# Turn of y's first a-half one output-projection part earlier, row of y's norms twelve matmuls later

## The chip, the cores and the metric

The kernel runs on all 8 cores of one Trainium2 chip. Each core works on 256 of the 2048 positions (two tiles of 128 tokens) and on the tile ahead of them, and exchanges nothing with the others. The metric is the device time of the slowest core in microseconds, the median of the runs of a kernel; lower is better.

## What is computed

One decoder layer: a mixer with three head groups whose normalised outputs go through one output projection, and then a SwiGLU feed-forward. The lines that matter here (cut):

```python
merged = jnp.concatenate([rms_norm(attn_out, out_norm_attn),
                          rms_norm(conv_out, out_norm_conv),
                          rms_norm(mem_out, out_norm_mem)], axis=-1)
x = x + merged @ w_out                                   # called y below
yn = rms_norm(x, norm_ffn)
x = x + (jax.nn.silu(yn @ w_gate) * (yn @ w_up)) @ w_down   # hidden 2816
```

Every product is made to float32 accuracy from three float32r matmuls on a high and a low part of each operand (lines 214 to 216 in one helper, high x high, low x high, high x low).

## The kernel before

**Engines.** Each engine has its own list of instructions, written out by hand and run in order; they meet only in semaphores. PE (TensorE) makes the matmuls and the turns (transposes of 128x128 blocks, line 510). ACT makes the high parts of the weights (line 1004) and of y, takes banks out of PSUM, squares, takes logarithm and exponential for the norms. DVE makes the low parts (1379 for weights), adds the parts of the output projection into y. POOL refines each reciprocal root by a Newton step (221 to 224). SP issues the loads of the weight pieces.

**The place of the change** is where the mixer ends and the feed-forward begins, at about 112 to 129 us.

- `out_mem(t, n)` is the last of the three parts of the output projection, "with memory": for tile t and half n of the 1024 columns, 6 matmuls of 512 columns into a bank named mem{t}{n}. Their order is (0,0), (1,0), (0,1), (1,1). DVE's `add("mem", t, n, ..)` (line 1544) scales that bank by the norm and adds it to y, and with that y's tile t, half n is complete. DVE's order of these: mem00, an attention part, mem10, mem01, then the low parts of y's a-half, then mem11.
- `turn_y(t, b)` waits for the add of mem{t}{b} and turns the half: four 128x128 blocks into one bank. Half b = 0 is the a-half, so the banks are y0a, y1a, y0b, y1b.
- ACT's `high_y` (1156, four instructions a bank) rounds such a bank, DVE's `low_y` (1551, four a bank) takes the remainder and counts each block. ACT runs y0a, y1a, then piece 15's high part, y0b, the squares of y's tile 0, y1b, the squares of tile 1.
- `gate_up(0, half, which, k)` is 12 matmuls of 256 columns of the first pair of hidden blocks, on y before its norm: the norm's factor is multiplied in afterwards. "G" and "U" are gate and up, k the block. The first one waits block by block for y1a's low parts.
- `y_rstd_row()` (line 770) spreads the norms of the 256 tokens over all partitions: two matmuls of ones with a diagonal, which DVE makes (1558) once POOL has refined the root. ACT takes the row out (1163); the scaling of gate and up (DVE 1574, 1579) and the normalising of y (1598), with which all later pairs work, come after it.

After that the first pair's second half, the second pair, `first_down` and the loop over the pairs 2 to 10 follow, in which gate and up work on normalised y (`gate_up_part`, first at 148.51 us).

```python
def turn_y(t, b):
    U[f"mem{t}{b}"].wait_read(pe)
    use = U[f"y{t}{'ab'[b]}"]
    use.wait_free(pe)
    turn(use, 4 * b, m.y[:, t, :])
```

Of the kernel before, what the change touches and what calls it, by code (L numbers as in the profile page):

```python
# [56 lines left out]
def gu_piece(p, part):  # L57

    return FIRST_GU + 2 * p + part if p < 2 else FIRST_GU + 5 + 3 * (p - 2) + 2 * part
# [152 lines left out]
def three_passes(pe, out, sh, sl, mh, ml, start, stop):  # L212

    pe.matmul(out, sh, mh, start=start, stop=False)  # L214
    pe.matmul(out, sh, ml, start=False, stop=False)  # L215
    return pe.matmul(out, sl, mh, start=False, stop=stop)  # L216
# [96 lines left out]
def build(nc, d, out):  # L313
    with ExitStack() as ctx:
# [4 lines left out]
        U = {}  # L319
# [64 lines left out]
        def wait_split(engine, i):  # L384

            engine.wait_ge(s.low_ready, highs_after(i))
# [23 lines left out]
        def weights(a, i):  # L410
            return a[:, i % SPLIT_SLOTS, :]
# [4 lines left out]
        def own(slot):  # L416
            return slice(slot * P, (slot + 1) * P)
# [27 lines left out]
        with nc.Block() as block:  # L445
# [55 lines left out]
            def _(pe):  # L501
# [5 lines left out]
                def turn(use, at, of):  # L507

                    for c in range(4):
                        last = pe.transpose(use[:, c * P:(c + 1) * P], of[:, (at + c) * P:(at + c + 1) * P], m.ident[:, :])  # L510
                    last.then_inc(use.filled, 1)
# [182 lines left out]
                def mean_squares(name, chunks, mean, tiles):  # L694

                    if name in FOLDED:
                        pe.wait_ge(s.mix_folded, FOLDED.index(name) + 1)
                    else:
                        pe.wait_ge(s.mix_squared, mix(name))
                    use = U[f"stat_{name}"]  # L700
                    use.wait_free(pe)
                    for k, t in enumerate(tiles):
                        for c in chunks:
                            last = pe.matmul(use[:, k:k + 1], m.msq[:, c, own(t)], m.cols[:, mean:mean + 1],  # L704
                                             start=(c == chunks[0]), stop=(c == chunks[-1]))
                    last.then_inc(use.filled, 1)

                def out_part(group, t, n, i, chunks, at):

                    use = U[f"{group}{t}{n}"]  # L710
                    use.wait_free(pe)
                    for k, c in enumerate(chunks):
                        w = slice(at + k * (PIECE // len(chunks)), at + k * (PIECE // len(chunks)) + BANK)
                        done = three_passes(pe, use[:, :], m.mh[:, c, own(t)], m.ml[:, c, own(t)],
                                            weights(m.wh, i)[:, w], weights(m.wl, i)[:, w], k == 0, k == len(chunks) - 1)
                    done.then_inc(use.filled, 1)
# [14 lines left out]
                def out_mem(t, n):  # L731
                    if t == 0:
                        wait_split(pe, OUT_MEM)
                    U[f"mpv{t}"].wait_read(pe)
                    out_part("mem", t, n, OUT_MEM, (6, 7), n * BANK)
# [8 lines that stand above are left out]
                def gate_up(p, half, which, k):  # L744

                    i = gu_piece(p, half)
                    use = U[f"{which}{p}"]
                    if which == "G" and k == 0:
                        wait_split(pe, i)
                    if half == 0 and k == 0:  # L750
                        use.wait_free(pe)
                    for c in range(4):
                        if p == 0 and which == "G" and k == 0:
                            pe.wait_ge(s.yl_ready, 4 * SPLIT_Y.index("y1" + "ab"[half]) + c + 1)
                        at = c * BANK + 2 * P * "GU".index(which) + k * P
                        done = three_passes(pe, use[:, k * TOK:(k + 1) * TOK], weights(m.wh, i)[:, at:at + P], weights(m.wl, i)[:, at:at + P],
                                            m.yh[:, 4 * half + c, :], m.yl[:, 4 * half + c, :],
                                            half == 0 and k == 0 and c == 0, half == 1 and k == 1 and c == 3)
                    if half == 1 and k == 1:
                        done.then_inc(use.filled, 1)  # L760
                    elif which == "U" and k == 1:
                        done.then_inc(s.piece_used, 1)

                def y_rstd_row():

                    pe.wait_ge(s.ydiag_ready, 1)
                    use = U["ry"]
                    use.wait_free(pe)
                    for t in range(T):
                        last = pe.matmul(use[:, own(t)], m.ones[:, :], m.ydiag[:, t, :], start=True, stop=True)  # L770
                    last.then_inc(use.filled, 1)
# [178 lines left out]
                out_mem(0, 0)  # L950
                mean_squares("mem1", (6, 7), MEAN_C, (1,))
                out_mem(1, 0)
                out_mem(0, 1)
                turn_y(0, 0)
                turn_y(1, 0)
                out_mem(1, 1)
                turn_y(0, 1)
# [4 lines left out]
                gate_up(0, 0, "U", 1)  # L962
                gate_up(0, 1, "G", 0)
                gate_up(0, 1, "G", 1)
                y_rstd_row()
                gate_up(0, 1, "U", 0)
                gate_up(0, 1, "U", 1)
                for half in range(2):
                    for which in "GU":
# [985 lines left out]
```

## Time and profile before

| | us |
|---|---|
| median of 3 runs (304.72 to 305.00) | 304.97 |
| the profiled execution | 305.71 |
| its span on the slowest core, core 4 | 303.7 |
| spans of the eight cores | 301.7 to 303.7 |
| PE busy on core 4 | 295.8 (97%) |
| DVE / ACT / POOL busy | 248.3 / 196.2 / 24.0 |

The granted clock of TensorE is 0.999 or 1.000 of full speed on all cores. The span runs from the first to the last instruction; the profiled execution's time is 2.0 us above it. Starts and durations below are of core 4, in us from the start of its span. Matmuls overlap, so a duration of one is longer than the distance to the next, and that distance is what a matmul costs in a row of them.

### The profile page before, as it was taken

How to read it: one execution, taken by the hardware profiler on the slowest of the kernel's cores; microseconds unless marked ns; L12 is line 12 of the kernel's file. 1: busy time of each engine (PE TensorE's matmuls, PEld its weight loads, DVE VectorE, ACT ScalarE, POOL GpSimd, SP SyncE). 2: the span in 40 equal slices, each digit the busy share in tenths (PEclk: the TensorE clock that was granted, in tenths of full speed). 3: DMA queues.
4: the chain of work that ended last, by engine and by line, in shares of the span. 5: the costliest groups of instructions: out<-in, count | busy, mean ns of one | idle time of the engine just before them, and what ended most of it. 6: DMA issues, size and time to landing. Idle time of an engine off the chain costs nothing.

```text
span 303.7 us, 5145 instructions; the slowest of 8 cores (301.7 to 303.7 us)
## 1 busy us (share of the span) xinstructions
PE 295.8 (97%) x1992; PEld 264.4 (87%) x1992; DVE 248.3 (82%) x349; ACT 196.2 (65%) x327; POOL 24.0 (8%) x67
## 2 busy tenths in 40 slices
PE   7899999999999999999999999999999999999995
PEld 7678887899776788999899999999999999999994
DVE  0686884989888488899996797989979797979994
ACT  1467989796998868798534737373655565564630
POOL 1000152005212130200000000000000000000000
PEclk9999999999999999999999999999999999999999
DMA  6999996475004339732547191928474564830003
GB/s 107 289 323 320 342 339 231 137 219 200 2 1 159 121 138 285 271 140 69 209 136 278 45 324 55 291 119 242 176 217 200 173 244 139 277 140 0 0 3 138
DMA packets 8664, 53.90 MB, mean 177 GB/s; under 512 B 1088, under 2 KB 1216, under 8 KB 2880
## 3 DMA queue, kind: packets, MB, share of 16 engines
q1 hardware_dynamic: 8640, 53.57, 53.4%
q8 instruction: 16, 0.26, 0.3%
q14 instruction: 8, 0.07, 0.1%
HBM read 52.52 MB, written 1.05 MB: 176 GB/s over the span
## 4 chain that ended last, share of the span: by engine, by line
PE 92%; DMA 3%; DVE 2%; ACT 1%; POOL 1%; issue 0%; SPq 0%; POOLq 0%; ACTq 0%
PE bank L214 26%; PE bank L215 26%; PE bank L216 26%; DMA weights_raw<-in_pieces 3%; PE bank L652 2%; PE bank L663 2%; PE bank L510 2%; PE bank L544 2%; PE bank L540 1%; PE bank L542 1%; PE bank L677 1%; DVE y_low L1551 1%; ACT y_high L1156 1%; PE bank L690 1%; POOL log_y L221 1%; PE bank L704 0%
## 5 line engine op out<-in xcount | busy, mean ns | idle before, releaser
L214 PE MATMUL bank<-y_normed_high,weights_high 128*128 128x256 f32 x288 | 81.1, 281 | 0.0
L215 PE MATMUL bank<-y_normed_low,weights_high 128*128 128x256 f32 x288 | 81.0, 281 | 0.0
L216 PE MATMUL bank<-y_normed_high,weights_low 128*128 128x256 f32 x288 | 81.0, 281 | 0.0
L1379 DVE TENSOR_TENSOR weights_low<-weights_raw,weights_high 128x2048 fp32r<-128x2048 f32 (+1 forms) x34 | 73.0, 2146 | 9.5 <-ACT weights_high L1004 9.5
L1004 ACT ACTIVATE weights_high<-weights_raw 128x2048 fp32r<-128x2048 f32 (+1 forms) x34 | 60.9, 1797 | 2.8 <-DMA weights_raw<-in_pieces 1.8
L215 PEld LDWEIGHTS bank<-y_normed_low,weights_high 128*128 128x128 f32 x288 | 54.4, 189 | 0.8
L214 PEld LDWEIGHTS bank<-y_normed_high,weights_high 128*128 128x128 f32 x288 | 54.3, 189 | 0.8
L216 PEld LDWEIGHTS bank<-y_normed_high,weights_low 128*128 128x128 f32 x288 | 54.3, 189 | 0.0
L1187 ACT ACTIVATE gate_and_up<-bank 128x256 f32<-128x256 f32 x18 | 6.9, 384 | 48.0 <-PE bank L216 48.0
L1611 DVE TENSOR_TENSOR w_sums_low<-w_sums,w_sums_high 128x2048 fp32r<-128x2048 f32 (+2 forms) x10 | 20.8, 2078 | 9.6 <-ACT w_sums_high L1212 9.6
L1379 DVE TENSOR_TENSOR weights_low<-weights_raw_more,weights_high 128x2048 fp32r<-128x2048 f32 x10 | 22.9, 2287 | 0.0
L1004 ACT ACTIVATE weights_high<-weights_raw_more 128x2048 fp32r<-128x2048 f32 x10 | 19.1, 1912 | 0.0
L214 PE MATMUL bank<-y_high,weights_high 128*128 128x256 f32 x64 | 18.3, 285 | 0.5 <-DVE y_low L1551 0.5
L215 PE MATMUL bank<-y_low,weights_high 128*128 128x256 f32 x64 | 18.0, 282 | 0.0
L216 PE MATMUL bank<-y_high,weights_low 128*128 128x256 f32 x64 | 18.0, 281 | 0.0
L1212 ACT ACTIVATE w_sums_high<-w_sums 128x2048 fp32r<-128x2048 f32 (+2 forms) x10 | 17.4, 1740 | 0.0
L1194 ACT ACTIVATE hid_high<-hidden 128x512 fp32r<-128x512 f32 x10 | 6.3, 633 | 16.7 <-DVE hidden L1592 13.0
L1396 DVE TENSOR_TENSOR mem_kv<-bank,cols 128x512 f32<-128x512 f32 x10 | 6.6, 687 | 10.6 <-PE bank L510 10.6
L214 PE MATMUL bank<-x_high,weights_high 128*128 128x258 f32 (+1 forms) x48 | 14.1, 293 | 0.0
L215 PE MATMUL bank<-x_low,weights_high 128*128 128x258 f32 (+1 forms) x48 | 13.6, 284 | 0.0
L214 PE MATMUL bank<-weights_high,mix_high 128*128 128x512 f32 x32 | 13.6, 424 | 0.0
L216 PE MATMUL bank<-x_high,weights_low 128*128 128x258 f32 (+1 forms) x48 | 13.5, 282 | 0.0
(259 smaller groups left out, 683.1 us busy)
## 6 DMA issues: line engine op xcount, KB each, us to landing
weights_raw<-in_pieces SPq DMA_DIRECT2D x34, 1024.0 KB, 10.0
weights_raw_more<-in_pieces SPq DMA_DIRECT2D x10, 1024.0 KB, 9.8
weights_raw<-in_pieces SPq DMA_DIRECT2D x4, 512.0 KB, 11.7
mask<-in_masks SPq DMA_DIRECT2D x1, 1536.0 KB, 18.2
x_then_y<-in_x SPq DMA_DIRECT2D x2, 512.0 KB, 8.3
mem_rows<-in_mem SPq DMA_DIRECT2D x2, 512.0 KB, 16.4
out<-x_then_y SPq DMA_DIRECT2D x4, 256.0 KB, 2.1
halo_rows<-in_x SPq DMA_DIRECT2D x1, 512.0 KB, 11.7
```

The source lines that it names most:

```text
L214: pe.matmul(out, sh, mh, start=start, stop=False)
L215: pe.matmul(out, sh, ml, start=False, stop=False)
L216: return pe.matmul(out, sl, mh, start=False, stop=stop)
L510: last = pe.transpose(use[:, c * P:(c + 1) * P], of[:, (at + c) * P:(at + c + 1) * P], m.ident[:, :])
L544: done = pe.matmul(out, sh, ml, start=False, stop=(i == 1 and c == 3))
L1004: act.activation(rounded, rows, ACT.Copy).then_inc(s.high_ready, 1)
L1187: act.activation(m.sg[:, k, :], use[:, 0:TOK], ACT.Silu)
L1194: act.activation(m.hh[:, p % 2, :, :], m.hid[:, :, :], ACT.Copy).then_inc(s.hh_ready, 1)
L1212: act.activation(m.wsh[:, part, :], m.ws[:, part, :], ACT.Copy).then_inc(s.wsh_ready, 1)
L1379: dve.tensor_tensor(raw_and(m.wl, i)[1], rows, rounded, ALU.subtract).then_inc(s.low_ready, 1)
L1396: dve.tensor_tensor(m.kv[:, b, :].rearrange("p (c q) -> p c q", c=4), use[:, :].rearrange("p (c q) -> p c q", c=4), by, ALU.mult).then_inc ...
L1611: dve.tensor_tensor(m.wsl[:, part, :], m.ws[:, part, :], m.wsh[:, part, :], ALU.subtract).then_inc(s.wsl_ready, 1)
```

## The change

PE's list alone changes, in two places; the number of instructions, their operands and all waits stay. The moved instructions keep their waits, so these now stand elsewhere.

```diff
                 out_mem(0, 0)
                 mean_squares("mem1", (6, 7), MEAN_C, (1,))
                 out_mem(1, 0)
+                turn_y(0, 0)
                 out_mem(0, 1)
-                turn_y(0, 0)
                 turn_y(1, 0)
                 out_mem(1, 1)
                 turn_y(0, 1)
@@
                 gate_up(0, 1, "G", 0)
                 gate_up(0, 1, "G", 1)
+                gate_up(0, 1, "U", 0)
                 y_rstd_row()
-                gate_up(0, 1, "U", 0)
                 gate_up(0, 1, "U", 1)
```

On PE, at the third part of the output projection with memory (out_mem(0, 1), bank 7), before; bank 0 and bank 2 are y0a and y1a, emptied6 is DVE's add of mem00:

```order
L214 MATMUL bank7<-weights_high,mix_high 128x512 [waits emptied7,emptied2,low_ready]
L215 MATMUL bank7<-weights_low,mix_high 128x512
L216 MATMUL bank7<-weights_high,mix_low 128x512
L214 MATMUL bank7<-weights_high,mix_high 128x512
L215 MATMUL bank7<-weights_low,mix_high 128x512
L216 MATMUL bank7<-weights_high,mix_low 128x512
L510 MATMUL bank0<-ident,x_then_y 128x128 [waits emptied0,emptied6]
L510 MATMUL bank0<-ident,x_then_y 128x128 x3
L510 MATMUL bank2<-ident,x_then_y 128x128 [waits emptied2,emptied4]
L510 MATMUL bank2<-ident,x_then_y 128x128 x3
```

And the same place with the change:

```order
L510 MATMUL bank0<-ident,x_then_y 128x128 [waits emptied0,emptied6]
L510 MATMUL bank0<-ident,x_then_y 128x128 x3
L214 MATMUL bank7<-weights_high,mix_high 128x512 [waits emptied7,emptied2,low_ready]
L215 MATMUL bank7<-weights_low,mix_high 128x512
L216 MATMUL bank7<-weights_high,mix_low 128x512
L214 MATMUL bank7<-weights_high,mix_high 128x512
L215 MATMUL bank7<-weights_low,mix_high 128x512
L216 MATMUL bank7<-weights_high,mix_low 128x512
L510 MATMUL bank2<-ident,x_then_y 128x128 [waits emptied2,emptied4]
L510 MATMUL bank2<-ident,x_then_y 128x128 x3
```

The four turns of bank 0 have gone ahead of the six matmuls of bank 7; those of bank 2 stay behind them.

On PE, around the row of y's norms, before; bank 6 is the first pair's gate (G0), bank 7 its up (U0), bank 5 the row:

```order
L216 MATMUL bank6<-y_high,weights_low 128x256
L770 MATMUL bank5<-rstd_diagonals,ones 128x128 [waits emptied5,ydiag_ready]
L770 MATMUL bank5<-rstd_diagonals,ones 128x128
L214 MATMUL bank7<-y_high,weights_high 128x256
L215 MATMUL bank7<-y_low,weights_high 128x256
L216 MATMUL bank7<-y_high,weights_low 128x256
```

With the change:

```order
L214 MATMUL bank7<-y_high,weights_high 128x256
L215 MATMUL bank7<-y_low,weights_high 128x256
L216 MATMUL bank7<-y_high,weights_low 128x256
L770 MATMUL bank5<-rstd_diagonals,ones 128x128 [waits emptied5,ydiag_ready]
L770 MATMUL bank5<-rstd_diagonals,ones 128x128
L214 MATMUL bank7<-y_high,weights_high 128x256
```

The row has moved behind twelve of the 24 matmuls of bank 7 that it stood ahead of. The lists of ACT, DVE, POOL and SP are the same.

## Rows read from the trace of the kernel before

**Rows 1.** The page: busy time and share of the span; engines of the chain that ended last

```profile
PE 295.8 (97%) x1992; PEld 264.4 (87%) x1992; DVE 248.3 (82%) x349; ACT 196.2 (65%) x327; POOL 24.0 (8%) x67
PE 92%; DMA 3%; DVE 2%; ACT 1%; POOL 1%; issue 0%; SPq 0%; POOLq 0%; ACTq 0%
```

**Rows 2.** Waits of PE in the span: engine, line, released by: us, times, longest

```profile
PE bank L540 <- ACT weights_high L1010: 1.5, 1, 1.5
...
PE bank L510 <- DMA x_then_y<-in_x: 1.0, 1, 1.0
PE bank L214 <- DVE y_low L1551: 0.5, 1, 0.5
PE bank L770 <- DVE rstd_diagonals L1558: 0.4, 1, 0.4
```

**Rows 3.** Windows: stretch, its length, busy us of PE, PEld, DVE, ACT, POOL, granted clock, DMA

```profile
129.00:140.00 11.00, 11.00 (x95) 11.00 (x95) 10.68 (x14) 10.59 (x22) 0.00 (x0) 1.00 0.26 97
140.00:300.00 160.00, 160.00 (x1126) 149.51 (x1126) 141.06 (x165) 85.96 (x95) 0.00 (x0) 1.00 0.48 162
```

**Rows 4.** Chain that ended last, 115 to 119 us: start, us, what

```profile
115.35 0.45 PE bank L510 x4
...
115.82 1.15 ACT y_high L1156 x4
...
117.00 1.40 DVE y_low L1551 x5
118.39 0.14 issue
118.53 0.36 PE bank L214
```

**Rows 5.** Timeline of PE, 113 to 118 us: start, us, engine, line, operation

```profile
113.79 0.39 PE L214 MATMUL bank<-weights_high,mix_high 128*128 128x512 f32 x1
...
115.19 1.03 PE L510 MATMUL bank<-ident,x_then_y 128*128 128x128 f32 x8
115.98 0.48 PE L214 MATMUL bank<-weights_high,mix_high 128*128 128x512 f32 x1
```

**Rows 6.** Timeline of DVE, 112 to 118 us

```profile
112.72 0.75 DVE L1544 SCALAR_TENSOR_TENSOR x_then_y<-bank,rstd_mem,x_then_y 128x512 f32<-128x512 f32 x1 [0.24 <-POOL rstd_mem L224]
113.39 0.74 DVE L1544 SCALAR_TENSOR_TENSOR x_then_y<-bank,rstd_attn,x_then_y 128x512 f32<-128x512 f32 x1
...
115.48 0.75 DVE L1544 SCALAR_TENSOR_TENSOR x_then_y<-bank,rstd_mem,x_then_y 128x512 f32<-128x512 f32 x1 [0.64 <-PE bank L216]
```

**Rows 7.** Timeline of ACT, 112 to 116 us

```profile
112.86 1.90 ACT L1004 ACTIVATE weights_high<-weights_raw 128x2048 fp32r<-128x2048 f32 x1
115.82 2.17 ACT L1156 ACTIVATE y_high<-bank,cols 128x128 fp32r<-128x128 f32 x8 [1.07 <-PE bank L510]
```

**Rows 8.** Timeline of PE, 127 to 129 us

```profile
127.45 0.28 PE L216 MATMUL bank<-y_high,weights_low 128*128 128x256 f32 x1
128.16 0.71 PE L770 MATMUL bank<-rstd_diagonals,ones 128*128 128x128 f32 x4 [0.42 <-DVE rstd_diagonals L1558]
128.62 0.36 PE L214 MATMUL bank<-y_high,weights_high 128*128 128x256 f32 x1
```

**Rows 9.** Timeline of PE, 46 to 47 us, an earlier row of norms (x's)

```profile
46.10 0.69 PE L628 MATMUL bank<-rstd_diagonals,ones 128*128 128x128 f32 x4
46.55 0.48 PE L214 MATMUL bank<-weights_high,mem_high 128*128 128x512 f32 x1
```

**Rows 10.** Timeline of all engines behind the row, 128 to 149 us

```profile
128.91 0.39 ACT L1163 ACTIVATE rstd_row<-bank 128x256 f32<-128x256 f32 x1 [0.98 <-PE bank L770]
...
130.22 0.68 DVE L1574 TENSOR_TENSOR gate_and_up<-bank,rstd_row 128x512 f32<-128x512 f32 x1
...
143.88 2.29 DVE L1379 TENSOR_TENSOR weights_low<-weights_raw_more,weights_high 128x2048 fp32r<-128x2048 f32 x1
...
148.51 0.28 PE L214 MATMUL bank<-y_normed_high,weights_high 128*128 128x256 f32 x1
```

## The prediction

> **What bounds the kernel now.** I read the page first. PE is busy 97% of the span and holds 92% of the chain that ended last [rows 1]. So a change counts if it alters what PE does or how long PE waits, and the other engines count only where PE waits for them. Next, PE's list of waits. It has three at the start (for the first weights, for x, and a small one), and then exactly two in the rest of the program: 0.5 us for y's low part, released by DVE, and 0.4 us for the diagonals of y's norms, also released by DVE [rows 2]. These are the two places that the change touches. Third, the windows behind them: from 129 to 140 us and from 140 to 300 us PE is busy in every moment, at a granted clock of 1.00 [rows 3]. PE is the pace there and nobody else; whatever PE gains before 129 us should be carried to the end, unless it uncovers a new wait. The clock is already at the upper of its two levels (2.4 GHz) on both sides of the gaps, so no gain or loss by the clock is in the sum.
>
> The first wait has its cause in the chain [rows 4]. PE ends the turn of y0a at 115.80, ACT rounds its four blocks until 116.97, DVE runs five remainders in a row from 117.00 (four of y0a, then the first of y1a) and ends the fifth at 118.39, and PE starts at 118.53. The second is one step of the timeline: the row of norms starts at 128.16 after 0.42 of idle [rows 8].
>
> **The change, part by part.** No instruction is added or removed, so only positions count.
>
> *The moved turn.* Today six matmuls of 512 columns start at 113.79 and the eight turns at 115.19 [rows 5]. The moved turn of y0a starts at 113.79, 1.40 earlier. It needs DVE's add of mem00, which ran from 112.72 for 0.75, to 113.47 [rows 6]. In rows 4 PE began 0.14 after the DVE instruction it waited for, so the turn may start at 113.61; it has 0.18 to spare, and I cost it at nothing. It ends at 115.80 - 1.40 = 114.40.
>
> ACT stands in a weight piece until 112.86 + 1.90 = 114.76 [rows 7], today idles for 1.07, and now rounds y0a from about 114.78 to 115.93. That gain of 1.04 is not the answer, because DVE has something else ahead of y0a's remainders: the add of mem01. Its six matmuls now run behind the turn, and four turns cost PE 0.45 [rows 4]. So the add starts not at 115.48 but at 115.93 [rows 6]. From one such add to the next instruction takes 113.39 - 112.72 = 0.67, so DVE starts the remainders at 116.60 instead of 117.00. **0.40 earlier, set by mem01 and no longer by ACT.** The fifth remainder needs y1a rounded. y1a's turn stands behind the same PE work as before and ends at about 115.80 + 0.45 = 116.25, ACT is free by then and is done at 117.40, and DVE comes to it at 116.60 + 4/5 x 1.40 = 117.72. So it ends at 118.00, and PE starts at 118.14 instead of 118.53. PE's idle of about 0.5 shrinks to about 0.1. Bounds of the term: nothing, and all of the idle with the restart behind it, 0.5 + 0.18 = 0.68 (the 0.18 from the second wait, below). I take 0.40, the value that the DVE rows give.
>
> The eight turns in one group took 115.98 - 115.19 = 0.79 of PE's time [rows 5]; two groups of four at 0.45 are 0.90 at most. So the split costs between 0 and 0.11. The long group's last 0.08 lies under the matmul behind it in the same way as a short one's, so I take 0 and keep 0.1 for the range.
>
> *The later row.* Today the last matmul ahead of the row starts at 127.45 and the first behind it at 128.62: 1.17 [rows 8]. Without a wait that distance is one matmul, 11.00 / 95 = 0.12 [rows 3], and the row itself, for which an earlier row of the same form without a wait shows 46.55 - 46.10 = 0.45 [rows 9]: 0.57. The wait therefore costs **0.60**, and not the 0.42 listed as idle: after it the array fills again from empty. Is it gone? PE comes to the row's new place at 127.45 + 0.12 + 12 x 0.12 = 129.0, less the 0.40 gained above = 128.6. The diagonals were there at 128.15 at the latest, and should come 0.4 earlier too, since the chain to them starts at y1b's turn on PE. 0.45 to 0.85 to spare: gone.
>
> On such restarts the Trainium skill, "TensorE: Matmul & The Clock Gate", sections "Single matmul latency" and "Back-to-back issue gap", gives an isolated matmul of N columns (398 + N)/2.4 ns at the upper clock and one in a stream N/2.4 + 2.5. An estimate from that page for 128 columns is 219 against 56 ns, 0.16 us of restart; with the idle of 0.42 this would make the term 0.58 and the whole sum 0.98. The listed idle alone would make the sum 0.82. The rows' 0.18 of restart stands nearer to the page's, and I stay with 0.60 from the rows.
>
> *What the later row delays.* ACT takes the row out at 128.91 [rows 10] and has everything behind that: y kept in SBUF, silu, the high parts of later pieces. The row's matmuls start at 128.6 and not 128.16, so ACT gets it at about 129.35, and DVE may use it from 129.35 + 0.39 = 129.74. DVE used it at 130.22 [rows 10], straight behind a weight piece that starts when the diagonals are made; with those 0.4 earlier it comes at 129.82. The row is just in time. If it were not, the cover behind is this: the last thing that PE needs from this stretch is the low part of the first piece for normalised y, ended by DVE at 143.88 + 2.29 = 146.17, and PE uses it at 148.51. 2.34 to spare, and 1.34 when PE comes 1.00 earlier. A delay of 0.4 does not reach PE. I cost the later row at nothing.
>
> **Sum.** 0.40 + 0.60 = 1.00 us. The profiled execution would go from 305.71 to 304.71 and its span from 303.7 to 302.7. The profiled execution stands 0.74 above the median of the runs, 304.97; the difference holds for both, so the median goes to **303.97**.
>
> **Rivals.**
> 1. *The moved turn waits, or DVE does not start earlier.* The margin of the moved turn is 0.18. Each bit beyond it stops PE with mem01's matmuls queued behind, so DVE's add and remainders slip by as much, and at 0.4 the first term is gone: 304.37. For it: a small margin, of one core. Against: both sides of it hang on one another (the add starts after PE's own statistics), so it should be alike everywhere. By the restart of the page named above, a turn that has to wait at all would lose another 0.16, another estimate, and the sum would be 0.84.
> 2. *The row still waits.* The diagonals come 0.5 or more later than today, since ACT runs its list in another rhythm. Then only the first term stands: 304.57. Against: nothing in ACT's list ahead of y's squares is later than before.
> 3. *Taken back later.* A wait opens behind 129 us that PE's pace covers today: 304.97. For it: DVE and ACT are busy 10.68 and 10.59 of 11.00 us between 129 and 140 [rows 3], so they catch up with nothing there. Against: the 2.34 us of cover.
> 4. *Slower.* The late row stops ACT, silu and the normalised y come late, DVE's low part of that first piece misses PE at 148.51. Its price is the delay less the 2.34 of cover; for a loss beyond 0.61 us the low part would have to come 2.95 us later than now, which would give 305.6. What I can find of delay is the row's 0.4, and at worst that much once more on DVE.
> 5. *All of the first wait goes.* If DVE's add or its remainders come sooner than the rows say, the first term is 0.68: 303.69.
> 6. *The change does nothing*, since PE takes instructions in another order than listed: 304.97. The rows show PE in the order of its list, so this has hardly a chance.
>
> **How the numbers follow.** A measurement of this kernel can tell about 0.2%, 0.61 us, from no change: faster is below 304.36, slower above 305.58. Forecast 0.70, the first rival 0.12, the second 0.03, the third and sixth 0.07, slower 0.03, all of it 0.05. The forecast lies 0.39 inside the faster side; a few of its cases and half of the first rival's fall short of the bound. Faster 0.76, same 0.20, slower 0.04. The range reaches down to 303.5 (the larger first term, 303.69, and 0.2 of spread among runs) and up to 304.6 (only one of the two terms, 304.57). It leaves out the third rival, the slower case and a little of the forecast's spread.
>
> **What would show it.** In the new profile: the turn of y0a about 1.4 earlier with no wait of PE before it; the add of mem01 0.45 later and DVE's remainders 0.40 earlier, straight behind that add; ACT's y0a straight behind its weight piece; PE's wait for y's low part down to 0.1 or less; no wait at line 770; ACT's row about 0.4 later; PE busy all through 129 to 300 us. A wait of PE at line 510 at 113.8 us would show the first rival, one at 770 the second, and any PE wait behind 129 us the third or fourth.

## The result

| | before | changed |
|---|---|---|
| median of 16 runs each | 304.99 us | 303.84 us |
| ratio, 95% interval | | 0.996 (0.995 to 0.997) |
| spans of the eight cores in the profiled execution | 301.7 to 303.7 | 300.3 to 301.9 |

The change saves 1.15 us by the medians; 303.97 was predicted, 1.00 less than before. The ratios here and all times below leave out disturbed executions, in which some cores show a lower granted clock and the time is some per cent longer; one of the 16 of before is such, and without it their median is 304.98.

The changed kernel's slowest core is core 1. It is ahead of core 4 of before from the first weight pieces on, by 0.12 us at 12 us and by 0.46 at 16 us, far ahead of the place of the change. Starts can't be subtracted one from another, only distances. The same event in both, DVE's add of mem00, began at 112.72 [rows 6] and at 112.13, so core 1 runs 0.59 ahead of the times of before at that point.

The page of the changed kernel, the two lines that answer to [rows 1]:

```profile
PE 296.7 (98%) x1992; PEld 266.1 (88%) x1992; DVE 248.0 (82%) x349; ACT 196.2 (65%) x327; POOL 23.9 (8%) x67
PE 96%; DMA 2%; DVE 1%; issue 0%; SPq 0%
```

POOL has left the chain that ended last: the Newton step on y's norms, which stood in it at 125 to 127 us before, no longer holds PE. PE's waits in the changed kernel, all of them (engine, line, released by: us, times, longest):

```profile
PE bank L505 <- POOL ones L1848: 1.0, 1, 1.0
PE bank L510 <- DMA x_then_y<-in_x: 0.7, 1, 0.7
PE bank L544 <- DVE weights_low L1384: 0.2, 1, 0.2
```

Both waits of [rows 2] that lay behind the start are gone from the list, which leaves out the shortest idles; what is left at the first place is one of these. How that came about at the first place is in three timelines. PE, 113 to 118 us (a row with x4 is a group of turns; matmuls of lines 215 and 216 are left out):

```profile
113.20 0.60 PE L510 MATMUL bank<-ident,x_then_y 128*128 128x128 f32 x4
113.56 0.48 PE L214 MATMUL bank<-weights_high,mix_high 128*128 128x512 f32 x1
...
115.04 0.60 PE L510 MATMUL bank<-ident,x_then_y 128*128 128x128 f32 x4
115.40 0.48 PE L214 MATMUL bank<-weights_high,mix_high 128*128 128x512 f32 x1
...
116.87 0.60 PE L510 MATMUL bank<-ident,x_then_y 128*128 128x128 f32 x4
117.53 0.36 PE L214 MATMUL bank<-y_high,weights_high 128*128 128x256 f32 x1
```

DVE in the same stretch:

```profile
112.13 0.75 DVE L1544 SCALAR_TENSOR_TENSOR x_then_y<-bank,rstd_mem,x_then_y 128x512 f32<-128x512 f32 x1 [0.25 <-POOL rstd_mem L224]
...
115.34 0.75 DVE L1544 SCALAR_TENSOR_TENSOR x_then_y<-bank,rstd_mem,x_then_y 128x512 f32<-128x512 f32 x1 [1.09 <-PE bank L216]
116.01 2.15 DVE L1551 SCALAR_TENSOR_TENSOR y_low<-bank,cols,y_high 128x128 fp32r<-128x128 f32 x8
```

And ACT:

```profile
114.07 1.12 ACT L1156 ACTIVATE y_high<-bank,cols 128x128 fp32r<-128x128 f32 x4
115.68 1.14 ACT L1156 ACTIVATE y_high<-bank,cols 128x128 fp32r<-128x128 f32 x4 [0.49 <-PE bank L510]
```

ACT has y0a rounded at 115.19 (114.07 + 1.12), but DVE stands 1.09 for mem01's bank, adds it from 115.34 and begins the remainders at 116.01. Moved to the times of before (0.59 more) these are 115.93 and 116.60, where [rows 6] and [rows 4] had 115.48 and 117.00: the add 0.45 later, the remainders 0.40 earlier. The first matmul on y starts 5.40 after the add of mem00; before it was 118.53 - 112.72 = 5.81. The first place gave 0.41. What is left there: from the last turns to the first matmul on y 117.53 - 116.87 = 0.66, where the other two groups of turns are followed by a matmul after 0.36. PE of the kernel before, at the same place:

```profile
117.45 0.60 PE L510 MATMUL bank<-ident,x_then_y 128*128 128x128 f32 x4
118.53 0.36 PE L214 MATMUL bank<-y_high,weights_high 128*128 128x256 f32 x1 [0.48 <-DVE y_low L1551]
```

That is 1.08. The place had cost 1.08 - 0.36 = 0.72 and still costs 0.30.

The second place, PE of the changed kernel around the row:

```profile
127.86 0.28 PE L216 MATMUL bank<-y_high,weights_low 128*128 128x256 f32 x1
127.98 0.61 PE L770 MATMUL bank<-rstd_diagonals,ones 128*128 128x128 f32 x4
128.35 0.36 PE L214 MATMUL bank<-y_high,weights_high 128*128 128x256 f32 x1
```

From the last matmul ahead of the row to the first behind it: 0.49, where [rows 8] had 1.17. What comes behind the row, on all engines, 128 to 147 us:

```profile
128.63 0.39 ACT L1163 ACTIVATE rstd_row<-bank 128x256 f32<-128x256 f32 x1 [1.70 <-PE bank L770]
...
129.23 0.68 DVE L1574 TENSOR_TENSOR gate_and_up<-bank,rstd_row 128x512 f32<-128x512 f32 x1
130.08 0.69 DVE L1598 TENSOR_TENSOR y_turned<-y_turned,rstd_row 128x512 f32<-128x512 f32 x1 [0.17 <-ACT y_turned L1170]
...
142.98 2.28 DVE L1379 TENSOR_TENSOR weights_low<-weights_raw_more,weights_high 128x2048 fp32r<-128x2048 f32 x1
...
146.79 0.28 PE L214 MATMUL bank<-y_normed_high,weights_high 128*128 128x256 f32 x1
```

ACT got the row at 128.63 + 0.59 = 129.22 in the times of before, 0.31 later than in [rows 10]; DVE used it at 129.82, 0.40 earlier. The piece that PE needs next is ready at 145.26 and used at 146.79, a cover of 1.53.

**Distances on PE**, the measure for the rest of this text, are worked out from the traces as medians of the eight cores. *a*: from the last statistics matmul (line 704, ahead of out_mem(1, 0)) to the first matmul on y. *b*: from that one to the first matmul on normalised y. *c*: from the first matmul on normalised y to the end of the last matmul.

| | a | b | c |
|---|---|---|---|
| before | 6.50 | 29.98 | 151.90 |
| changed | 6.09 | 29.27 | 151.89 |

Of each kernel the eight cores agree within 0.04. The trace thus gives 0.41 + 0.71 = 1.12, nothing is given back in the 152 us behind, and the medians' 1.15 is this and scatter.

### The profile page after: what moved, and what is told of

Its sections match the earlier page's. It is cut to its first block, busy times and chain, and to the rows that moved or that the text cites. A ratio compares the mean times of both kernels' runs of the same rounds, so it can differ in the third digit from the quotient of the medians.

```text
span 301.9 us, 5145 instructions; the slowest of 8 cores (300.3 to 301.9 us)
## 1 busy us (share of the span) xinstructions
PE 296.7 (98%) x1992; PEld 266.1 (88%) x1992; DVE 248.0 (82%) x349; ACT 196.2 (65%) x327; POOL 23.9 (8%) x67
## 4 chain that ended last, share of the span: by engine, by line
PE 96%; DMA 2%; DVE 1%; issue 0%; SPq 0%
PE bank L214 27%; PE bank L216 27%; PE bank L215 27%; PE bank L510 3%; PE bank L652 2%; PE bank L663 2%; DMA x_then_y<-in_x 2%; PE bank L544 2%; PE bank L540 1%; PE bank L542 1%; PE bank L677 1%; PE bank L505 1%; PE bank L690 1%; PE bank L704 0%; DVE x_then_y L1623 0%; DVE mem_kv L1396 0%
```

## The experiments

Line numbers from 1100 on are one higher in the kernel with the row 48 matmuls later.

**One half alone.** The first keeps the first hunk of the change, the second the second hunk.

```diff
                 out_mem(1, 0)
+                turn_y(0, 0)
                 out_mem(0, 1)
-                turn_y(0, 0)
```

> Only the turn of y0a moved; the row stays at its old place. Theory (two waits of PE, each with its own cause, and the chain to the diagonals starts at y1b's turn on PE and moves with PE): the first matmul on y comes 6.09 us after the last statistics matmul instead of 6.50, the wait at the row stays at 0.42, 0.41 us faster than before, 304.6. Rival (the diagonals keep their own time, so that PE's head start is spent in the wait for them): the wait at the row grows to 0.8 and the time is that of before, 305.0.

Measured: 304.64 us, ratio to before 0.9993 (0.9982 to 1.0005); *a* 6.09, *b* 29.98. PE's waits from 105 us on:

```profile
PE bank L770 <- DVE rstd_diagonals L1558: 0.4, 1, 0.4
```

The time alone can't tell 0.41 us from none. The trace can: *a* is that of the changed kernel and the wait at the row did not grow. The diagonals move with PE, and the first half is worth 0.41 by itself.

```diff
                 gate_up(0, 1, "G", 1)
-                y_rstd_row()
                 gate_up(0, 1, "U", 0)
+                y_rstd_row()
                 gate_up(0, 1, "U", 1)
```

> Only the row moved; the turn stays at its old place. Theory (the wait cost the idle of 0.42 and a restart of 0.29 behind it, 0.71 in all): no wait at the row, 0.71 us faster than before, 304.3. Rival (a wait costs its listed idle and nothing more): 0.42 faster, 304.6. Rival (the row's gain in the changed kernel needed the earlier turn): under 0.4.

Measured: 304.44 us, ratio to before 0.9976 (0.9968 to 0.9985), 0.5 to 1.0 below before; *a* 6.50, *b* 29.28. PE's only wait behind the start:

```profile
PE bank L214 <- DVE y_low L1551: 0.5, 1, 0.5
```

The second half is worth 0.70 by itself, more than its listed idle (0.42 on core 4, 0.44 in the median of the cores). The interval of the times, 0.5 to 1.0, hardly parts 0.7 from 0.42; *b* does. The halves add up: 0.41 + 0.70 = 1.11, against 1.12 together.

**The row earlier instead of later.**

```diff
+                y_rstd_row()
                 gate_up(0, 1, "G", 1)
-                y_rstd_row()
                 gate_up(0, 1, "U", 0)
```

> The kernel before with the row 12 matmuls EARLIER, ahead of the second block of the gate. Theory (the diagonals set the time of the row, whatever PE does around it): PE idles 0.42 + 12 x 0.118 = 1.83 at the row, 1.41 us slower than before, 306.4. Rival (the diagonals would be made earlier, as somebody on their chain waits for PE at this place): less than 1 us slower.

Measured: 307.43 us, ratio to before 1.0084 (1.0071 to 1.0097), 2.4 slower and not 1.4. The wait itself is as expected. From the waits of PE on core 5:

```profile
PE bank L770 <- DVE rstd_diagonals L1558: 1.8, 1, 1.8
```

The rest is the clock. Windows of core 5, then of core 7 (stretch, length, busy us of PE, PEld, DVE, ACT, POOL, granted clock, DMA share, GB/s):

```profile
124.00:128.00 4.00, 2.15 (x18) 1.95 (x18) 3.10 (x4) 3.03 (x6) 2.27 (x4) 1.00 0.63 236
128.00:132.00 4.00, 4.00 (x23) 4.00 (x22) 2.55 (x3) 3.76 (x10) 0.00 (x0) 0.57 0.33 74
132.00:136.00 4.00, 4.00 (x36) 4.00 (x35) 2.35 (x4) 0.90 (x3) 0.00 (x0) 1.00 0.52 193
```

```profile
124.00:128.00 4.00, 2.14 (x19) 1.94 (x18) 3.10 (x4) 3.02 (x7) 2.00 (x4) 1.00 0.40 150
128.00:132.00 4.00, 4.00 (x36) 4.00 (x36) 2.43 (x4) 3.92 (x10) 0.00 (x0) 1.00 0.46 129
```

PE idled 1.85 us on core 5 and 1.86 on core 7. On core 5 the granted clock then fell for most of the next stretch from the upper to the lower level (2.4 to 1.2 GHz; 23 matmuls instead of 36 in 4 us), on core 7 it did not. *b* on core 7 is 31.40, 1.42 above before, which is the 12 x 0.118 of the expectation; the median core has 32.91, another 1.5. Six of the eight cores show the drop in this execution, each within 1.5 us of the end of the wait. In the four runs of this kernel 16 of 32 cores have a mean granted clock of 0.995 or less, in the 22 runs of before beside it 7 of 176. The time rises by 2.4 and not by 2.9 because the slowest core sets it: core 3 reached this stage last and kept its clock (span 304.3), core 5 was 0.34 ahead of it and dropped (305.5). So the theory of the diagonals holds on the cores whose clock stayed, and a second cost of waiting showed that neither theory had. Why the clock fell on some cores and not on others was not tried.

**The turn one part earlier still.** The changed kernel with

```diff
+                turn_y(0, 0)
                 out_mem(1, 0)
-                turn_y(0, 0)
                 out_mem(0, 1)
```

> The changed kernel with the turn of y0a one part earlier still, ahead of out_mem(1, 0), where DVE's add of mem00 is not done. In the changed kernel the add ends 1.18 us after that place. Theory (the place of the change is the first at which the turn doesn't wait; one part earlier PE stands, and everything behind it on PE with it): PE waits about 1.3 at the turn, and the time is 1.2 to 1.5 us above the changed kernel, 0.1 to 0.4 above before: 305.1 to 305.4. Rival (an earlier turn helps further, as ACT gets y0a sooner, and the wait is paid by the idle behind): at or below the changed kernel, 303.8.

Measured: 305.48 us, ratio to before 1.0007 (0.9990 to 1.0024); *a* 7.29, *b* 29.27. PE on core 4:

```profile
112.15 0.66 PE L510 MATMUL bank<-ident,x_then_y 128*128 128x128 f32 x4 [1.26 <-DVE x_then_y L1544]
112.56 0.48 PE L214 MATMUL bank<-weights_high,mix_high 128*128 128x512 f32 x1
```

PE stands 1.26 and *a* grows by 1.20 over the changed kernel; all of the 1.12 is gone. The wait is paid by everything behind it, as expected, and at about its listed idle. Of the three places tried the changed one is the best: one part behind it costs 0.41, one part ahead 1.20.

**The row later still.** First behind all 24 matmuls of the up bank:

```diff
                 gate_up(0, 1, "U", 0)
-                y_rstd_row()
                 gate_up(0, 1, "U", 1)
+                y_rstd_row()
```

> The changed kernel with the row 12 matmuls later still, 24 behind its old place. ACT gets it 1.41 us later and DVE's chain to the low part of the first piece for normalised y slips by about 1.2. In the changed kernel PE comes 1.53 us after that piece is ready. Theory (cover of 1.53): no new wait of PE, or one under 0.1, and the time of the changed kernel, 303.8 to 303.95. Rival (DVE and ACT have no slack behind the row, so the delay is passed on to the end): 1.2 slower than the changed kernel, 305.0.

Measured: 304.04 us, ratio to before 0.996 (0.9941 to 0.9979); *a* 6.08, *b* 29.27, *c* 152.01. Timelines of DVE and PE on core 2:

```profile
129.43 0.69 DVE L1574 TENSOR_TENSOR gate_and_up<-bank,rstd_row 128x512 f32<-128x512 f32 x1 [1.17 <-ACT rstd_row L1163]
...
143.36 2.28 DVE L1379 TENSOR_TENSOR weights_low<-weights_raw_more,weights_high 128x2048 fp32r<-128x2048 f32 x1
```

```profile
145.75 0.33 PE L214 MATMUL bank<-y_normed_high,weights_high 128*128 128x256 f32 x1
145.92 0.28 PE L215 MATMUL bank<-y_normed_low,weights_high 128*128 128x256 f32 x1
```

DVE stood 1.17 for the row and its chain to the piece slipped by 1.41 over the changed kernel (measured from the last statistics matmul, 33.82 to 35.23), where about 1.2 was expected. The cover of 1.53 took it: the piece is ready at 145.64 and PE uses it at 145.75. PE now touches it, though no wait is listed: the first distance is 0.17 instead of 0.12, and at the next such piece, ready at 153.48 and used at 153.57, it is 0.19. These two are most of the 0.12 more in *c*, which the times can't tell from none. Then the row in the middle of the second pair, behind gate_up(1, 0, "G", 1):

```diff
-                y_rstd_row()
                 gate_up(0, 1, "U", 1)
                 for half in range(2):
                     for which in "GU":
                         for k in range(2):
                             gate_up(1, half, which, k)
+                            if (half, which, k) == (0, "G", 1):
+                                y_rstd_row()
```

> The changed kernel with the row 36 matmuls later than in it, 48 behind its old place, in the middle of the second pair's gate. ACT gets it 4.2 us later. Theory (the cover of 1.53 is used up): DVE's chain slips by about 4.0 and PE stands about 2.5 us in all, at first_down or at the first piece for normalised y; 306.0 to 306.7. Rival (PE's pace hides the row anywhere): as the changed kernel, 303.8.

Measured: 307.07 us in a single run, so without an interval; it lies above the 306.0 to 306.7 that was expected. The trace is read on cores 2 to 7, whose granted clock is 1.00: *a* 6.09, *b* 32.04, 2.77 more than the changed kernel, where about 2.5 was expected, and *c* 152.07, another 0.18. PE's waits from 100 us on, core 7:

```profile
PE bank L214 <- DVE weights_low L1380: 1.7, 1, 1.7
PE bank L214 <- ACT rstd_row L1164: 0.5, 1, 0.5
```

The 1.7 (1.65) is at first_down. The 0.5 (0.47) comes first in time: it is at the matmuls that follow the row, in the up bank of the second pair, which is the row's bank and had to be emptied. Together 2.12 of the 2.77; the rest is loss beyond the listed idle again. The row can be hidden, but not anywhere; a late row turns into waits of PE somewhere between 12 and 36 matmuls behind its new place.

**What sets DVE's start.** The changed kernel, with the remainders of y0a ahead of the add of mem01:

```diff
-                add("mem", 0, 1, "attn")
                 low_y("y0a")
+                add("mem", 0, 1, "attn")
                 low_y("y1a")
```

> The changed kernel, with DVE making y0a's remainders ahead of the add of mem01 instead of behind it. Theory (in the changed kernel DVE's row of remainders starts when the add of mem01 is done, 0.82 after ACT has y0a): the remainders of y0a start 0.8 earlier, with ACT's rounding, but the add of mem01 ends 0.95 later and the turn of y0b now waits for it: the first matmul on y comes 0.2 to 0.3 later than in the changed kernel, 304.05 to 304.15. Rival (the add of mem01 sets nothing, ACT or the turn of y1a does): the first matmul on y not later, 303.8 or below.

Measured: 304.00 us, ratio to before 0.9961 (0.9947 to 0.9975); *a* 6.03, 0.06 below the changed kernel. All engines on core 2:

```profile
113.96 1.13 DVE L1551 SCALAR_TENSOR_TENSOR y_low<-bank,cols,y_high 128x128 fp32r<-128x128 f32 x4 [0.98 <-ACT y_high L1156]
...
115.01 0.74 DVE L1544 SCALAR_TENSOR_TENSOR x_then_y<-bank,rstd_mem,x_then_y 128x512 f32<-128x512 f32 x1
...
115.81 0.66 PE L510 MATMUL bank<-ident,x_then_y 128*128 128x128 f32 x4
...
116.22 0.36 PE L214 MATMUL bank<-y_high,weights_high 128*128 128x256 f32 x1
```

The remainders do start straight behind ACT's rounding, so it was the add of mem01 that held them, and the turn of y0b does wait for the later add. But the sum for the time was wrong by sign: 0.2 to 0.3 later was expected, and it is 0.06 earlier. I had added the turn's new wait to the old distance of 0.66 behind it. The new wait takes the place of the old one: PE loses 0.20 ahead of the turn (0.44 from the matmul ahead of it instead of 0.23), y1a's first remainder is ready while the turns run, and the first matmul follows 0.41 behind them.

**The remainders interleaved.** Of the 0.66 between the last turns and the first matmul on y, 0.30 are still a wait by the reckoning above. This kernel has y1a's first remainder made one place sooner.

```diff
-                low_y("y0a")
-                low_y("y1a")
+                low_y("y0a", (0, 1, 2))
+                low_y("y1a", (0, 1, 2))
+                low_y("y0a", (3,))
+                low_y("y1a", (3,))
@@
-                            pe.wait_ge(s.yl_ready, 4 * SPLIT_Y.index("y1" + "ab"[half]) + c + 1)
+                            pe.wait_ge(s.yl_ready, (4, 5, 6, 8)[c] if half == 0 else 4 * SPLIT_Y.index("y1b") + c + 1)
```

`low_y` takes the blocks to make as an argument (not shown), and ACT's later copy of y0a out of its bank waits for all eight remainders now.

> The changed kernel, and DVE makes the remainders of the a-half in the order y0a blocks 0 1 2, y1a blocks 0 1 2, y0a 3, y1a 3 instead of y0a 0-3, y1a 0-3; PE waits for the count that each block now has. Theory (in the changed kernel PE still stands for y1a's first remainder, the fifth in DVE's row: 0.66 from the last turn group to the first matmul on y where 0.36 is the price without a wait): that remainder comes one place, 0.26, earlier, the distance falls to 0.36 to 0.4, 0.25 to 0.3 us faster than the changed kernel, 303.55 or a ratio of 0.995 to before. Rival (the 0.66 is the price of going from turns to the first matmuls on y and no wait): as the changed kernel.

Measured: 303.76 us, ratio to before 0.9959 (0.9946 to 0.9971); *a* 5.91, *b* and *c* as in the changed kernel. PE on core 2:

```profile
116.33 0.60 PE L510 MATMUL bank<-ident,x_then_y 128*128 128x128 f32 x4
...
116.80 0.36 PE L214 MATMUL bank<-y_high,weights_high 128*128 128x256 f32 x1
```

The distance fell to 0.47 and 0.18 was gained, less than the 0.25 to 0.3 expected. ACT on that core ended the rounding of y1a at 116.27 (115.13 + 1.14), and DVE, which began its row at 115.46 and takes 0.26 for each, could have come to the fourth place at 116.24 and started it 0.07 later: ACT looks like the next one to wait for, but that was not tried apart. Both kernels once more, on one chip:

> The changed kernel once more, on the chip of the interleaved one, so that the two can be compared. Theory: 1.1 us below the kernel before (ratio 0.9963), first matmul on y 6.09 us after the last statistics matmul. Rival (part of the 1.15 us that were measured came from chance, since the trace gives 1.12): under 0.9.

> The interleaved remainders once more, beside the changed kernel. The trace had the first matmul on y 0.18 us earlier than the changed kernel and all behind it alike. Theory (0.18 is kept to the end): 1.3 us below the kernel before, ratio 0.9957, 0.2 below the changed kernel, at the limit of what these rounds can tell. Rival: the same time as the changed kernel, in the trace too.

Measured there (ratios to before): changed 304.52 us, ratio 0.9952 (0.9929 to 0.9975); interleaved 304.16 us, ratio 0.9943 (0.9922 to 0.9963); before 305.87 us. *a* 6.08 and 5.91, *b* 29.29 and 29.28. The trace repeats 0.17 to 0.18; the times lie in that order both times, but their intervals overlap. Both kernels are further below before than expected (1.35 and 1.71 us by the medians, against 1.1 and 1.3), within wide intervals: for the changed kernel 0.8 to 2.2 us. The times alone would leave room for its rival of under 0.9; *a* and *b* do not. The interleaved kernel is the fastest of the study by the trace.

## Why the prediction held, point by point

- **Two waits of PE, and PE paces all behind them.** Held: *c* is the same to 0.01, and no wait opened behind 129 us. At the start PE has four waits and not the three that were counted; 1.0 us for POOL (line 505) was left out. It is in no term of the sum.
- **First term, 0.40, set by the add of mem01.** Measured 0.41, with the add 0.45 later and the remainders 0.40 earlier as worked out. The first half alone gave the same. That the first wait was nearly spent (0.1 left) was right as idle: 0.06, from the turns' end at 116.87 + 0.60 = 117.47 to 117.53. As a cost it was not: 0.72 stood there before, above the bound of 0.68, and 0.30 remained, of which the interleaved kernel took 0.18. Elsewhere the next matmul starts 0.24 before such a group of turns ends (113.56 against 113.20 + 0.60), so a wait eats this overlap first and shows as idle only beyond it. The term came out right because it was taken from DVE's rows and not from PE's idle.
- **The moved turn waits for nothing.** Held, with the margin of 0.18 that was worked out: DVE's add ends at 112.13 + 0.75 = 112.88, the turn could start 0.14 later at 113.02 and starts at 113.20. The split of the eight turns cost nothing, as assumed, though the 0.36 of four and the 0.79 of eight [rows 5] look like a gain. The matmul behind a group has to be counted too, as its own distance is 0.32 (113.56 to 113.88) instead of 0.23. A group of four then costs 0.44 (0.354 and 0.086), two of them 0.88, and the group of eight had cost 0.87.
- **Second term, 0.60: the mis-sized one.** The mechanism was right, the size was 0.71. The row without a wait costs 0.49 between its neighbours and not the 0.57 that I took from the row of x's norms [rows 9], which stands between other matmuls; why it is 0.08 longer there was not tried. From 1.17 to 0.49 is 0.68 on the two cores shown; in the median of the eight cores it is 1.18 to 0.48, 0.70, and core 4 had the shortest of before. The choice against the listed idle was right: the wait cost 0.26 to 0.27 more than it (0.68 less 0.42 on core 4, 0.71 less 0.44 in the medians). The rows say where this lies: 0.16 is lost overlap, since the matmul ahead of the row takes 0.28 from start to end and the next one starts 0.12 behind it where nothing waits, and 0.09 is the row's own start (0.46 from it to the next matmul after the wait [rows 8], 0.37 without it). The prediction's estimate from the Trainium skill, "TensorE: Matmul & The Clock Gate", sections "Single matmul latency" and "Back-to-back issue gap", 0.16 us of restart, has the same sign and is smaller. The Trainium skill states its latency formula for a bf16 matmul. The latter of these sections also puts a real stream of weight loads and matmuls of 128 columns at about 81 ns each, by which the estimate would be 0.14.
- **The later row is covered.** Held: the row was in time for DVE to the hundredth (129.82), the cover measured 1.53 where 1.34 was predicted: PE came 1.12 earlier and not 1.00, and DVE had the piece ready 0.32 earlier, which I had not counted. The rows placed 24 and 48 matmuls behind the old place showed that the cover is finite and that a late row does turn into waits of PE.
- **The clock is out of the sum.** Held for idles of 0.4 and 0.5 us. It would not have held for the wait of 1.85 us in the kernel with the row earlier.
- **The slower rival** would have needed 2.95 us of delay; the row 48 behind, with 2.77 us of loss in *b*, is akin to it, but PE stood there for a bank and at first_down, ahead of the piece that the rival named.

## What to carry to other kernels

When the busiest engine waits at only two places, price each wait by the distance between the instructions around it, not by the idle that is listed, and take the price without a wait from the same neighbours, as a place with no listed idle can still hold 0.3 us. When an operand is made earlier, follow the engine that consumes it: the gain is set by the last thing queued ahead of it there, here an add that itself became later. And when an instruction is moved off one wait, measure the cover of all that stands behind it, because one place further can cost more than the change gave.

## What the hardware showed that was not expected

- An idle of 1.85 us of PE was followed on six of eight cores by a drop of the granted clock to the lower level (on core 5 0.57 in the mean of 128 to 132 us) and cost those cores another 1.5 us, and on two cores by none. A wait of 1.26 us (the turn one part earlier) showed no drop on any of the eight cores, one of 1.65 us (the row 48 behind) none on the six cores read.
- What a wait costs beyond its listed idle depends on the overlap that it takes away. It was 0.26 to 0.27 us at the row, behind a matmul that the next one would have overlapped by 0.16. At the first matmul on y of the changed kernel it was 0.24 of 0.30. At the turn one part earlier it was nothing (1.20 for a listed 1.26): the statistics matmul ahead of it takes 0.25 and the next one starts 0.26 behind it even without a wait.
